# The up products of two feed-forward layers as seven block products in place of eight

## Chip, cores and metric

One Trainium2 (trn2) chip, one core. The metric is the device time of one execution in microseconds; lower is better. The engines are TensorE (PE; its weight loads are listed as PEld), VectorE (DVE), ScalarE (ACT), GpSimd (POOL) and SyncE (SP, which only issues loads here).

## What is computed

A transformer over 512 tokens with 1024 features: two attention layers, each followed by a feed-forward part, then a hybrid layer of several branches with its own feed-forward part, in fp32. The change lies in the feed-forward parts of the first two layers:

```python
def sq_relu_mlp(h, w_up, w_down):
    return jnp.square(jax.nn.relu(h @ w_up)) @ w_down
# per layer: x = x + sq_relu_mlp(rmsnorm(x, g_mlp[l]), w_up[l], w_down[l])
# h: 512 x 1024, w_up: 1024 x 4096, w_down: 4096 x 1024, fp32
```

## The kernel before

The stream x is kept transposed in SBUF (xT: 8 chunks of 128 features, 512 tokens each). Every product is made of three matmuls in a rounded fp32 format (fp32r), for precision: both operands are split into a high half (the value rounded) and a low half (the remainder), and high x high, high x low and low x high are added in PSUM (matmul3, lines 540 to 544). The stationary operand is a 128x128 block of the weights, the moving one 512 tokens of a chunk.

**Weights** come in units, listed in one plan in the order of their use. A unit of the large matrices is 2048 columns per partition: 8 chunks of 128 rows by 256 output features. SP loads a unit into one of two raw buffers (load_unit, line 492) as soon as the unit two places back is split. ACT writes the high half (line 519), DVE the low half (line 528), each into one of two split buffers, which are free when PE has finished the unit two places back. ACT and DVE work through the plan at places written out by hand: round_upto and split_upto stand between their other work.

**A layer** (mlp_tensor, mlp_scalar, mlp_vector, mlp_pool, lines 1519 to 1584) goes through the 4096 hidden features in four blocks s=0..3 of 1024. An up block is four units, that is eight tiles of 128 hidden features x 512 tokens, one PSUM bank each, 24 matmuls of 512 columns a tile. DVE takes a tile out of PSUM with relu times rstd (line 1564), POOL squares it (line 1584), ACT writes the high half of the hidden chunk (line 1540) and DVE the remainder (line 1553). The down block of four units follows; DVE adds its tiles onto xT (line 635). There are two hidden buffers, used in turn. The norm's factor per token, rstd, is not in h: its h halves (lines 643 and 648) are x times the gain, and rstd comes in behind the product. It is found meanwhile: ACT squares the chunks, POOL adds them up, PE sums over partitions (tensor_stream_total) and spreads the root (tensor_stream_factor).

**The opening.** The last product of the attention part (a_o or b_o) ends with a unit whose two tiles are made chunk by chunk, so that h's chunks 0 to 5, which overwrite its input, can be written as they come free (scalar_stream_open and vector_stream_open with released true, lines 666 and 685). The first up unit is made chunk by chunk too, and waits for each low half.

PSUM has 8 banks, taken in turn; each engine runs its own program in order and waits on semaphores. POOL and DVE run most of their instructions on SBUF operands; which of them read PSUM is seen by "bank" in the rows.

Of the kernel before, what the change touches and what calls it, by code (L numbers as in the profile page):

```python
# [101 lines left out]
UNIT_COLUMNS = 2048  # L102

# [225 lines left out]
def build_program(nc, a, out):  # L329
    with ExitStack() as ctx:  # L330
# [55 lines left out]
        mlp_hidden, mlp_squares = [], []  # L386
        for layer in range(2):
# [8 lines left out]
            mlp_hidden.append([pair(f"hidden{layer}{n}", NC, T, scope=layer_scope) for n in range(2)])  # L396
            view = open_room(f"mlp_room{layer}", 2, layer_scope)
            mlp_squares.append([view(n * T, T) for n in range(2)])
# [42 lines left out]
        raw_in = [signal(f"weight_in{n}") for n in range(2 * N_RAW)]  # L441
        skew_out, bias_in, misc_in, dn_in, out_done = (signal(n) for n in ("skew_out", "bias_in", "misc_in", "dn_in", "out_done"))
# [10 lines left out]

        def unit_shape(u):
            _, _, kc, ranges, _ = plan[u][1]
            return kc, sum(c1 - c0 for c0, c1 in ranges)

        def lay_out(units, slots):
# [3 lines left out]
            for u in units:  # L462
                kc, width = unit_shape(u)
                size = 1 if kc * width <= half_columns else 2
# [9 lines left out]
        raw_at, raw_before = lay_out(range(len(plan)), N_RAW)  # L474
        split_at, split_before = lay_out(halved, N_SPLIT)
# [8 lines left out]
        def split_flat(u, half):  # L484
            kc, width = unit_shape(u)
            return unit_pair[half][:, split_at[u]:split_at[u] + kc * width]
# [5 lines left out]
        def load_unit(sp, u):  # L492
            w, r0, kc, ranges, _ = plan[u][1]
            for v in raw_before[u] + ([u - 2 * N_RAW] if u >= 2 * N_RAW else []):
                if plan[v][1][4]:
# [14 lines left out]

        def round_upto(act, u):

            while act.units <= min(u, len(plan) - 1):
                v = act.units
                if plan[v][1][4]:
                    act.wait_ge(*raw_in[v % (2 * N_RAW)].when("unit", v))
                    for before in split_before[v]:
                        act.wait_ge(*tile_full.when("unit", before))
                    act.e.activation(split_flat(v, 0), raw_flat(v), ACT.Copy).then_inc(*rounded.mark(("unit", v)))  # L519
                act.units += 1  # L520

        def split_upto(dve, u):

            while dve.units <= min(u, len(plan) - 1):
                v = dve.units
                if plan[v][1][4] and split_by(v) is split:
# [158 lines left out]
        def vector_stream_open(dve, st, name, per, gain, released, after=None):  # L685
# [16 lines left out]
            for c in range(NC - 2, NC):  # L702
                vector_stream_low(dve, st, c, gain)
# [2614 lines left out]
```

## Time and profile before

| | |
|---|---|
| Time, median of 3 runs | 2288.02 us (2287.29 to 2290.5) |
| Profiled execution, span | 2287.4 us |
| PE busy | 98%, 10869 matmuls |
| DVE, ACT, POOL busy | 49%, 37%, 18% |
| w_up and w_down loads, 1 MB each | 5.1 to 5.4 us to landing |
| HBM traffic | 86 GB/s over the span |

The profile is of one execution; its span (first to last instruction) stands 0.6 us under the median of the times. "Busy" is the time in which at least one instruction of an engine was under way. Matmuls overlap, so the distance between two starts, not the duration, tells what one costs. "x<-y" names what an instruction writes and reads; L and a number is the line of the kernel. A row "xN" in a timeline merges N neighbours, with their time together.

### The profile page before, as it was taken

How to read it: one execution, taken by the hardware profiler on the slowest of the kernel's cores; microseconds unless marked ns; L12 is line 12 of the kernel's file. 1: busy time of each engine (PE TensorE's matmuls, PEld its weight loads, DVE VectorE, ACT ScalarE, POOL GpSimd, SP SyncE). 2: the span in 40 equal slices, each digit the busy share in tenths (PEclk: the TensorE clock that was granted, in tenths of full speed). 3: DMA queues.
4: the chain of work that ended last, by engine and by line, in shares of the span. 5: the costliest groups of instructions: out<-in, count | busy, mean ns of one | idle time of the engine just before them, and what ended most of it. 6: DMA issues, size and time to landing. Idle time of an engine off the chain costs nothing.

```text
span 2287.4 us, 26145 instructions
## 1 busy us (share of the span) xinstructions
PE 2245.5 (98%) x10869; PEld 1830.4 (80%) x10869; DVE 1115.6 (49%) x1725; ACT 855.4 (37%) x1284; POOL 401.5 (18%) x352
## 2 busy tenths in 40 slices
PE   7899999999999999999999999999999999999998
PEld 6468888888876678888888878888888888888887
DVE  3874433434236644344346676553333446465553
ACT  5664221223225633222134474542322343233343
POOL 0561110112200012001032303332101211000020
PEclk9899999999999999999999999999999999999999
DMA  4203223222360022222345512224355233333331
GB/s 160 82 4 126 93 92 111 92 92 97 99 200 24 1 92 92 94 92 92 101 88 93 47 37 61 53 47 74 63 104 93 92 92 92 111 92 99 95 110 56
DMA packets 222660, 196.30 MB, mean 86 GB/s; under 512 B 7704, under 2 KB 216036, under 8 KB 222413
## 3 DMA queue, kind: packets, MB, share of 16 engines
q1 hardware_dynamic: 220573, 189.08, 31.2%
q0 software_dynamic: 1936, 5.53, 0.7%
q8 instruction: 86, 1.41, 0.3%
q14 instruction: 33, 0.27, 0.0%
q10 hardware_dynamic: 32, 0.01, 0.0%
HBM read 192.49 MB, written 4.74 MB: 86 GB/s over the span
## 4 chain that ended last, share of the span: by engine, by line
PE 90%; DVE 5%; ACT 3%; DMA 1%; issue 1%; POOL 1%; SPq 0%; DVEq 0%; POOLq 0%; ACTq 0%
PE bank L542 24%; PE bank L544 24%; PE bank L543 24%; PE bank L2434 5%; PE bank L2620 2%; PE bank L865 2%; PE bank L1762 1%; PE bank L716 1%; PE bank L726 1%; DVE dsa_latents L1219 1%; DVE small L1217 1%; DVE weight_lo L528 1%; PE bank L1637 0%; PE bank L849 0%; DVE hybrid_step L2549 0%
## 5 line engine op out<-in xcount | busy, mean ns | idle before, releaser
L542 PE MATMUL bank<-h_hi,weight_hi 128*128 128x512 f32 (+1 forms) x1568 | 616.5, 393 | 4.7 <-DVE h_lo L648 3.6
L544 PE MATMUL bank<-h_hi,weight_lo 128*128 128x512 f32 (+1 forms) x1568 | 612.9, 391 | 0.0
L543 PE MATMUL bank<-h_lo,weight_hi 128*128 128x512 f32 (+1 forms) x1568 | 612.7, 391 | 0.0
L528 DVE TENSOR_TENSOR weight_lo<-weight_raw,weight_hi 128x2048 fp32r<-128x2048 f32 (+3 forms) x179 | 378.5, 2115 | 358.8 <-ACT weight_hi L519 358.7
L519 ACT ACTIVATE weight_hi<-weight_raw 128x2048 fp32r<-128x2048 f32 (+3 forms) x182 | 318.1, 1748 | 336.8 <-PE bank L544 312.8
L542 PEld LDWEIGHTS bank<-h_hi,weight_hi 128*128 128x128 f32 (+1 forms) x1568 | 294.8, 188 | 68.3 <-issue 7.3
L544 PEld LDWEIGHTS bank<-h_hi,weight_lo 128*128 128x128 f32 (+1 forms) x1568 | 294.6, 188 | 63.4
L543 PEld LDWEIGHTS bank<-h_lo,weight_hi 128*128 128x128 f32 (+1 forms) x1568 | 294.8, 188 | 61.4
L542 PE MATMUL bank<-hidden_hi,weight_hi 128*128 128x512 f32 x512 | 202.0, 394 | 0.0
L544 PE MATMUL bank<-hidden_hi,weight_lo 128*128 128x512 f32 x512 | 200.8, 392 | 0.0
L543 PE MATMUL bank<-hidden_lo,weight_hi 128*128 128x512 f32 x512 | 199.0, 389 | 0.0
L635 DVE TENSOR_TENSOR xT<-bank,xT 128x512 f32<-128x512 f32 x112 | 77.1, 690 | 223.7 <-PE bank L544 223.7
L1584 POOL TENSOR_TENSOR mlp_room<-mlp_room 128x512 f32<-128x512 f32 x64 | 86.1, 1347 | 524.5 <-DVE mlp_room L1564 524.5
L1540 ACT ACTIVATE hidden_hi<-mlp_room 128x512 fp32r<-128x512 f32 x64 | 40.5, 633 | 245.5 <-POOL mlp_room L1584 245.5
L664 POOL TENSOR_TENSOR norm_scratch<-norm_scratch 128x512 f32<-128x512 f32 x35 | 46.1, 1318 | 398.3 <-ACT norm_scratch L656 397.9
L544 PEld LDWEIGHTS bank<-hidden_hi,weight_lo 128*128 128x128 f32 x512 | 96.1, 188 | 22.5
L543 PEld LDWEIGHTS bank<-hidden_lo,weight_hi 128*128 128x128 f32 x512 | 96.1, 188 | 21.3
L542 PEld LDWEIGHTS bank<-hidden_hi,weight_hi 128*128 128x128 f32 x512 | 96.4, 188 | 19.1
L1564 DVE SCALAR_TENSOR_TENSOR mlp_room<-bank,norm_scratch 128x512 f32<-128x512 f32 x64 | 43.9, 689 | 101.5 <-PE bank L544 95.7
L2434 PE MATMUL bank<-h_hi,weight_hi 128*128 128x512 f32 x208 | 83.9, 403 | 0.9 <-DVE weight_lo L528 0.9
L2434 PE MATMUL bank<-h_hi,weight_lo 128*128 128x512 f32 x208 | 83.1, 400 | 0.0
L2434 PE MATMUL bank<-h_lo,weight_hi 128*128 128x512 f32 x208 | 83.0, 399 | 0.0
(424 smaller groups left out, 3118.6 us busy)
## 6 DMA issues: line engine op xcount, KB each, us to landing
weight_raw<-in_w_down SPq DMA_DIRECT2D x40, 1024.0 KB, 5.1
weight_raw<-in_w_up SPq DMA_DIRECT2D x32, 1024.0 KB, 5.4
weight_raw<-in_w_up SPq DMA_DIRECT2D x44, 512.0 KB, 5.1
weight_raw<-in_w_in SPq DMA_DIRECT2D x20, 1024.0 KB, 9.0
weight_raw<-in_w_in SPq DMA_DIRECT2D x24, 512.0 KB, 7.6
weight_raw<-in_w_kv_shared SPq DMA_DIRECT2D x6, 1024.0 KB, 4.9
weight_raw<-in_w_branch SPq DMA_DIRECT2D x6, 1024.0 KB, 5.0
weight_raw<-in_a_w_o SPq DMA_DIRECT2D x4, 1024.0 KB, 5.4
```

The costliest lines, as they stand in the source:

```text
L519: act.e.activation(split_flat(v, 0), raw_flat(v), ACT.Copy).then_inc(*rounded.mark(("unit", v)))
L528: dve.e.tensor_tensor(split_flat(v, 1), raw_flat(v), f32(split_flat(v, 0)), ALU.subtract).then_inc(*split.mark(("unit", v)))
L542: pe.e.matmul(o, w[0], x[0], start=start, stop=False)
L543: pe.e.matmul(o, w[0], x[1], start=False, stop=False)
L544: return pe.e.matmul(o, w[1], x[0], start=False, stop=stop)
L635: dve.e.tensor_tensor(xT[:, tile, :], banks.of(*name, tile), xT[:, tile, :], ALU.add).then_inc(*st.dve.mark(name + (tile,), ("x", tile)))
L664: pool.e.tensor_tensor(scratch[0], scratch[0], square_buffer(c), ALU.add).then_inc(*st.pool.mark(("part", c)))
L865: done = pe.e.matmul(bank[:, n * P:T], value_tile(n), self.turned[j % 2][:, n, n * P:T], start=first and n == 0, stop=last and n == NT - 1)
L1564: dve.e.scalar_tensor_tensor(squares[n % 2], banks.of("up", layer, s, c), 0.0, rstd, ALU.max, ALU.mult).then_inc(*st.dve.mark(("relu", s, c)))
L1584: pool.e.tensor_tensor(buf, buf, buf, ALU.mult).then_inc(*st.pool.mark(("squared", s, c)))
L2434: done = pe.e.matmul(banks.of(*item), w[part == 2], x[part == 1], start=i == 0, stop=i == 23)
L2620: done = pe.e.matmul(bank[:, tiles[t]], lhs(t), rhs(t), start=True, stop=True)
```

## The change

Two chunks of w_up's rows and two tiles of its columns form a 2x2 matrix of blocks, and two chunks of h with two halves of the tokens (256 each, "early" and "late") another. The product of the two, eight block products, is made with seven and sums of blocks (a form of Strassen's algorithm with shared sums). It holds for 15 of the 16 up units of each layer; the first (s=0, n=0) stays as it was.

- **PE** (fast_unit) makes per unit seven products p1, p2, p5, p6, p4, p3, p7 in this order, each 4 pairs of chunks x 3 matmuls of 256 columns. p6 and p7 are added onto p1's bank, p3 onto p5's, in PSUM (matmul3 with onto). p6 waits until ACT has taken p1 out, p3 until p5 is taken, p7 until p6 is taken.
- **Weights.** A fast unit has four parts of 1024, 1024, 512 and 1024 columns (two raw blocks; two sums; one raw block; two sums), each rounded by ACT and split by DVE into a half slot, which is free when that part of the unit before is used up. The sums are made by POOL (pool_sums: four additions of 512 columns a unit), at fixed places between its other work: after unit 0 of a block for unit 2, after unit 1 for unit 3, after unit 3 for the first two of the next block.
- **Tokens.** Four combinations of each pair of h's chunks are made once a layer during the opening (scalar_fast_open, vector_fast_open), with high and low halves.
- **Behind the product.** ACT takes p1, p5, p6 and p4 out of PSUM, DVE adds p2, p3 and p7 from PSUM onto them, and makes relu(x) times x in one instruction; POOL multiplies by rstd, which now holds 1/(mean of squares + eps), with no root; ACT and DVE write the hidden halves as before. The first unit's relu and square are ACT's.
- There is one hidden buffer in place of two, and the rounding and splitting calls (round_behind, split_behind) name the last part whose slots must be free.
- The scratch for POOL's DMA descriptors is set to 8192.

The diff's core:

```diff
+        def pool_sums(pool, u):
+            before = fast[fast.index(u) - 1] if u != fast[0] else None
...
+            pool.wait_ge(*raw_in[u % (2 * N_RAW)].when("unit", u))
+            if before is not None:
+                pool.wait_ge(*split.when("unit", before, 1))
+            pool.e.tensor_tensor(s1, blocks[:, 1, 0], blocks[:, 1, 1], ALU.add).then_inc(*sums.mark())
+            pool.wait_ge(*sums.last())
+            pool.e.tensor_tensor(s2, s1, blocks[:, 0, 0], ALU.subtract).then_inc(*sums.mark((u, 0)))
+            if before is not None:
+                pool.wait_ge(*split.when("unit", before, 3))
+            pool.wait_ge(*sums.last())
+            pool.e.tensor_tensor(s4, blocks[:, 0, 1], s2, ALU.subtract).then_inc(*sums.mark())
+            pool.e.tensor_tensor(s3, blocks[:, 0, 0], blocks[:, 1, 0], ALU.subtract).then_inc(*sums.mark((u, 1)))
...
+        def fast_unit(pe, layer, s, n, before, st, meanwhile=None):
...
+            def add(bank, part, m, operand, start, *marks):
+                for p in range(NC // 2):
+                    done = matmul3(pe, bank[:, 0:HALF], fast_columns(u, part, m, p), operand(p), start and p == 0, p == NC // 2 - 1,
+                                   not start)
+                done.then_inc(*tile_full.mark(*marks))
...
+            pe.wait_ge(*split.when("unit", u, 0))
+            add(first, 0, 0, lambda p: stream(p, 0, late), True, tag + ("p1",))
...
+            add(bank, 0, 1, lambda p: stream(p, 1, late), True, tag + ("p2",), ("unit", u, 0))
...
+            pe.wait_ge(*split.when("unit", u, 1))
+            pe.wait_ge(*before.dve.when("combined_lo", NC // 2 - 1))
+            add(second, 1, 0, lambda p: combined(p, 0), True, tag + ("p5",))
+            pe.wait_ge(*st.act.when(*tag, "p1"))
+            add(first, 1, 1, lambda p: combined(p, 1), False, tag + ("p6",), ("unit", u, 1))
...
+            pe.wait_ge(*split.when("unit", u, 2))
+            add(bank, 2, 0, lambda p: combined(p, 3), True, tag + ("p4",), ("unit", u, 2))
+            pe.wait_ge(*split.when("unit", u, 3))
+            pe.wait_ge(*st.act.when(*tag, "p5"))
+            add(second, 3, 0, lambda p: stream(p, 1, early), False, tag + ("p3",))
+            pe.wait_ge(*st.act.when(*tag, "p6"))
+            add(first, 3, 1, lambda p: combined(p, 2), False, tag + ("p7",), ("unit", u, 3))
...
+        def mlp_scalar(act, layer, st, before, scalar_close):
...
+                    round_behind(act, unit_items[u][0] - 1)
+                    if (s, n) != (0, 1) and n:
+                        high(s, 2 * n - 2)
...
+                    take(tag, "p1", "a", buf[:, 0, HALF:T])
...
+                    elif n:
+                        high(s, 2 * n - 1)
+                    round_behind(act, unit_items[u][0])
...
+                    take(tag, "p5", "b", buf[:, 1, 0:HALF])
+                    take(tag, "p6", "a", buf[:, 0, 0:HALF])
+                    round_behind(act, unit_items[u][1])
+                    take(tag, "p4", "d", buf[:, 1, HALF:T], tag + ("d",))
+                    round_behind(act, unit_items[u][2])
...
+        def mlp_vector(dve, layer, st, vector_close):
...
+                    split_behind(dve, unit_items[u][0] - 1)
+                    if (s, n) == (0, 2):
+                        remainder(0, 0)
+                        remainder(0, 1)
+                    if n and (s, n) != (0, 1):
+                        remainder(s, 2 * n - 2)
+                    add(tag, "p2", "c", "p1", buf[:, 0, HALF:T], [tag + ("c",)])
+                    if n and (s, n) != (0, 1):
+                        remainder(s, 2 * n - 1)
+                    for part in range(3):
+                        split_behind(dve, unit_items[u][part])
+                    add(tag, "p3", "b", "p6", buf[:, 0, 0:HALF], [tag + ("b",)])
+                    relu_square(s, 2 * n)
+                    add(tag, "p7", "a", "p4", buf.rearrange("q i (b t) -> q i b t", b=2)[:, 1], [tag + ("a",)])
+                    relu_square(s, 2 * n + 1)
...
         def mlp_pool(pool, layer, before, st):
...
-                    pool.e.tensor_tensor(buf, buf, buf, ALU.mult).then_inc(*st.pool.mark(("squared", s, c)))
+                    x = squares[c // 2 % 2][:, c % 2, :]
+                    pool.wait_ge(*(st.dve.when("relu", s, c) if s or c > 1 else st.act.when("up_square", c)))
+                    pool.e.tensor_tensor(x, x, rstd, ALU.mult).then_inc(*st.pool.mark(("squared", s, c)))
+                    if c % 2:
+                        k = s * UPS + c // 2
+                        for ahead in {0: (k + 2,) if s else (), 1: (k + 2,), 2: (), 3: (k + 1, k + 2)}[c // 2]:
+                            if ahead <= len(ups):
+                                pool_sums(pool, ups[ahead - 1])
```

## Rows read from the trace of the kernel before

**Rows 1.** The page: engines over the span, and the granted TensorE clock in 40 slices
```profile
PE 2245.5 (98%) x10869; PEld 1830.4 (80%) x10869; DVE 1115.6 (49%) x1725; ACT 855.4 (37%) x1284; POOL 401.5 (18%) x352
...
PEclk9899999999999999999999999999999999999999
```

**Rows 2.** The page: chain that ended last, by engine and by line
```profile
PE 90%; DVE 5%; ACT 3%; DMA 1%; issue 1%; POOL 1%; SPq 0%; DVEq 0%; POOLq 0%; ACTq 0%
...
PE bank L542 24%; PE bank L544 24%; PE bank L543 24%; PE bank L2434 5%; PE bank L2620 2%; PE bank L865 2%; PE bank L1762 1%; PE bank L716 1%; PE bank L726 1%; DVE dsa_latents L1219 1%; DVE small L1217 1%; DVE weight_lo L528 1%; PE bank L163
```

**Rows 3.** Timeline of PE: start us, length us, engine, line, operation
```profile
302.23 0.40 PE L542 MATMUL bank<-h_hi,weight_hi 128*128 128x512 f32 x1
...
345.80 0.40 PE L542 MATMUL bank<-hidden_hi,weight_hi 128*128 128x512 f32 x1
```

**Rows 4.** Timeline of PE, key/value stage: first of 96 matmuls, and the one behind them
```profile
599.34 0.28 PE L542 MATMUL bank<-weight_hi,h_hi 128*128 128x256 f32 x1
...
610.85 0.40 PE L542 MATMUL bank<-h_hi,weight_hi 128*128 128x512 f32 x1
```

**Rows 5.** Timeline of PE: first matmul of the down block that ends at 302.23
```profile
258.26 0.40 PE L542 MATMUL bank<-hidden_hi,weight_hi 128*128 128x512 f32 x1
```

**Rows 6.** Groups by form (count | busy us, mean ns | idle us), and a load (KB, us)
```profile
L519 ACT ACTIVATE weight_hi<-weight_raw 128x2048 fp32r<-128x2048 f32 x146 | 278.5, 1908 | 334.9 <-PE bank L544 311.8 <-DMA weight_raw<-in_b_w_in 16.1 <-DMA weight_raw<-in_a_w_o 5.2
...
L519 ACT ACTIVATE weight_hi<-weight_raw 128x1024 fp32r<-128x1024 f32 x29 | 30.5, 1056 | 0.1
...
L1540 ACT ACTIVATE hidden_hi<-mlp_room 128x512 fp32r<-128x512 f32 x64 | 40.5, 633 | 245.5 <-POOL mlp_room L1584 245.5
...
L857 ACT ACTIVATE nsa_room<-bank 128x256 f32<-128x256 f32 x16 | 6.2, 385 | 0.0
...
L528 DVE TENSOR_TENSOR weight_lo<-weight_raw,weight_hi 128x2048 fp32r<-128x2048 f32 x145 | 334.3, 2306 | 343.3 <-ACT weight_hi L519 343.1
...
L528 DVE TENSOR_TENSOR weight_lo<-weight_raw,weight_hi 128x1024 fp32r<-128x1024 f32 x27 | 33.3, 1237 | 8.4 <-ACT weight_hi L519 8.4
...
L2888 DVE TENSOR_TENSOR hybrid_step<-hybrid_kept,bank 128x256 f32<-128x256 f32 x6 | 2.5, 422 | 8.1 <-PE bank L2821 8.0
...
L3102 POOL TENSOR_TENSOR ffn_room<-ffn_room 128x512 f32<-128x512 f32 x22 | 28.4, 1291 | 302.2 <-DVE ffn_room L3084 302.2
...
L1737 POOL TENSOR_TENSOR compression<-compression,params 128x496 f32<-128x496 f32 x8 | 12.1, 1552 | 14.7 <-DVE compression L1701 14.7
...
weight_raw<-in_w_up SPq DMA_DIRECT2D x32, 1024.0 KB, 5.4
```

**Rows 7.** Timelines of POOL and DVE where they meet
```profile
954.08 1.04 POOL L1584 TENSOR_TENSOR mlp_room<-mlp_room 128x512 f32<-128x512 f32 x1 [48.03 <-DVE mlp_room L1564]
...
259.07 0.68 DVE L1553 TENSOR_TENSOR hidden_lo<-mlp_room,hidden_hi 128x512 fp32r<-128x512 f32 x1
...
259.23 1.42 POOL L1584 TENSOR_TENSOR mlp_room<-mlp_room 128x512 f32<-128x512 f32 x1 [2.57 <-DVE mlp_room L1564]
...
1637.34 4.60 POOL L2922 TENSOR_TENSOR hybrid_kept<-hybrid_kept,hybrid_step 128x512 f32<-128x512 f32 x2 [4.27 <-DVE hybrid_kept L2912]
...
1638.00 2.77 DVE L528 TENSOR_TENSOR weight_lo<-weight_raw,weight_hi 128x2048 fp32r<-128x2048 f32 x1
...
1806.64 0.68 DVE L2973 TENSOR_TENSOR h_lo<-merge_room,h_hi 128x512 fp32r<-128x512 f32 x1
...
1807.24 0.69 DVE L2990 TENSOR_TENSOR merge_room<-bank,merge_room 128x512 f32<-128x512 f32 x1
...
1807.84 1.20 DVE L2973 TENSOR_TENSOR h_lo<-merge_room,h_hi 128x512 fp32r<-128x512 f32 x1
...
1806.81 3.39 POOL L3006 TENSOR_TENSOR merge_room<-merge_room 128x512 f32<-128x512 f32 x2 [25.16 <-DVE merge_room L2990]
```

**Rows 8.** Timelines at the opening of layer 0's feed-forward: DVE, then PE
```profile
213.92 1.43 DVE L648 SCALAR_TENSOR_TENSOR h_lo<-xT,params,h_hi 128x512 fp32r<-128x512 f32 x2
...
224.60 0.48 PE L542 MATMUL bank<-h_hi,weight_hi 128*128 128x512 f32 x1
```

More of the change, by code:

```diff
@@ L494, in load_unit @@
             for v in raw_before[u] + ([u - 2 * N_RAW] if u >= 2 * N_RAW else []):
-                if plan[v][1][4]:
+                if v in fast:
+                    sp.wait_ge(*split.when("unit", v, 2))
+                    sp.wait_ge(*sums.when(v, 1))
+                elif plan[v][1][4]:
                     sp.wait_ge(*split_by(v).when("unit", v))
@@ new lines, in fast_columns, with round_item @@
+        def fast_columns(u, part, n, p):
+            at = split_at[u, part] + (4 * n + p) * P
+            return [unit_pair[half][:, at:at + P] for half in range(2)]
+        def round_item(act, item):
+            u, part = item
+            if u in fast and part % 2:
+                act.wait_ge(*sums.when(u, part // 2))
+            else:
+                act.wait_ge(*raw_in[u % (2 * N_RAW)].when("unit", u))
+            for before in split_before[item]:
+                act.wait_ge(*tile_full.when(*item_name(before)))
+            if u in fast:
+                act.e.activation(part_operand(u, part, 0), part_source(u, part), ACT.Copy).then_inc(*rounded.mark(item_name(item)))
+            else:
+                act.e.activation(split_flat(u, 0), raw_flat(u), ACT.Copy).then_inc(*rounded.mark(item_name(item)))
@@ L1519, in mlp_tensor @@
         def mlp_tensor(pe, layer, before, st):
+            hid = mlp_hidden[layer]
             for s in range(D_FF // D):
[L1521 removed]
                 if s == 0:
[L1523 to L1527 removed]
@@ L1529, in mlp_scalar @@
-        def mlp_scalar(act, layer, st, scalar_close):
-            squares = mlp_squares[layer]
-            for s in range(D_FF // D):
-                hid = mlp_hidden[layer][s % 2]
-                for c in range(NC):
-                    round_upto(act, unit_of(("up", layer, s), c, 2) + 1)
-                    if s == 0 and c == 0:
-                        scalar_stream_factor(act, st, unit_at["up", layer, 0, 2])
-                    act.wait_ge(*st.pool.when("squared", s, c))
-                    if s > 1:
-                        act.wait_ge(*tile_full.when("down", layer, s - 2, NC - 1))
-                    act.e.activation(hid[0][:, c, :], squares[(s * NC + c) % 2], ACT.Copy).then_inc(*st.act.mark(("hidden", s, c)))
+                    unit_by_chunk(pe, ("up", layer, 0), 0, 0, h_chunk, lambda t: (st.act, ("relu", t)), stream_ready(before))
@@ new lines, in mlp_tensor @@
+                    tensor_stream_total(pe, before, st)
+                for n in range(s == 0, UPS):
+                    fast_unit(pe, layer, s, n, before, st, (lambda: tensor_stream_factor(pe, st)) if (s, n) == (0, 1) else None)
+                source, ready = (lambda k: chunk(hid, k)), (lambda k: (st.dve, ("hidden", s, k)))
+                freed = lambda t: (st.dve, ("down", layer, s, t))
+                unit_by_chunk(pe, ("down", layer, s), 0, 0, source, freed, ready)
+                for t in range(2, NC):
+                    product_tile(pe, ("down", layer, s, t), unit_of(("down", layer, s), t, 2), t % 2, source, freed(t), None, t % 2 == 1)
@@ L1572, in mlp_vector @@
+                        if c and c % 2 == 0:
+                            split_behind(dve, item_at[unit_at["down", layer, s, c // 2 - 1], 0])
                         if s:
@@ L3267, in start @@
             engine = Engine(e)
-            engine.units = 0
+            engine.item = 0
             return engine
```

313 lines of the change are left out of this document (236 added, 77 removed).

## The prediction

> **What bounds the kernel now.** Read the page first: TensorE (PE) is busy for 98% of the span at full granted clock, and every other engine for under half of it [rows 1]. The chain that ended last says the same in another way: 90% of it is PE work, and three lines of matmuls (542 to 544) hold 72% [rows 2]. So a microsecond of PE work removed is a microsecond gained, as long as nobody makes PE wait. What a matmul costs must not be read from its duration (0.39 us), since matmuls overlap; the distance between starts counts. The up block s=1 of layer 0 begins at 302.23 and the down block behind it at 345.80 [rows 3]: 43.57 us for 192 matmuls of 512 columns, 0.2269 us each, with no gap. Layer 1 is built the same way. All durations are from the profiled execution (span 2287.4 us, 0.6 us under the 2288.02 us median); I add differences to the median.
>
> **Term 1, matmuls removed.** A unit is 256 columns of w_up with 8 chunks of 128 rows. Before: 2 tiles x 8 chunks x 3 = 48 matmuls of 512 columns, 10.89 us. After: 7 products x 4 chunks x 3 = 84 matmuls of 256 columns. The work falls by an eighth, but each weight load now serves half the columns. The same 256-column form runs in the key/value stage: 96 of them from 599.34 to 610.85 [rows 4] are 0.1199 us each, not the 0.1135 of a half. So a unit takes 84 x 0.1199 = 10.07 us, 0.82 less. 30 units are fast (15 per layer: the first of a layer stays plain): 24.6 us. Bounds: at 0.1135 the units take 9.53 us and the gain is 40.7 us; at 0.1211 (the 1% by which the down block [rows 5], 43.97 us for 192, is slower than the up block) it is 21.5 us. I take the measured 0.1199, the nearest row.
>
> A rule to weigh against these rows is in the Trainium skill, TensorE: Matmul & The Clock Gate, section Back-to-back issue gap: spacing N/2.4 + 2.5 ns, thus 109 and 216 ns. By it the estimate for this term would be 30 x (48 x 0.216 - 84 x 0.109) = 36 us. The trace disagrees at both sizes (120 and 227 ns).
>
> **Term 2, the other engines inside a unit.** From here a unit is 10.07 us and a product 1.44. Prices [rows 6, 7]: ACT rounds 1024 columns in 1.06 and 2048 in 1.91, writes a hidden chunk in 0.63, takes 256 columns of PSUM in 0.39. DVE splits 2048 in 2.29, 1024 in 1.22 (1.24 mean), does 512 in 0.69, adds 256 from PSUM in 0.42. POOL adds 512 in 1.29.
> - Weights: 3 roundings of 1024 and one of 512 for one of 2048; ACT in all 3 x 1.06 + 0.62 + 4 x 0.39 + 2 x 0.63 = 6.6 us of 10.07. ACT alone would be hidden.
> - DVE: splits 3 x 1.22 + 0.69, two remainders and two relu-squares 2.8, adds 0.42 + 0.69: 8.3 us. Alone hidden too.
> - POOL: two scalings by rstd, and four weight sums, 6 x 1.29 = 7.7 us. The page's nearest dearer row (line 1737: 496 elements, 1.55) is the upper bound, 9.3.
> - Loads: one MB per unit as before, 5.4 us to landing [rows 6], asked for at least a unit ahead: nothing. SP waits also for POOL's sums, which stand half a unit before the split that it waited for anyway: nothing.
>
> **Term 3, POOL against DVE.** The two do not run beside each other when DVE reads two SBUF operands. In [rows 7] a POOL square alone takes 1.04 us; with such a DVE instruction begun 0.16 us earlier, 1.42: it stands still until that one ends. At 1637.34 two POOL products (2.58 alone) take 4.60, because DVE's split slips in between, and the split takes 2.77 in place of 2.29: it got its turn 0.48 late, 1.14 after POOL began. At 1806.81 they alternate: DVE's remainder of 1806.64 lets POOL in at about 1807.2, and the next remainder, issued at 1807.84, takes 1.20 in place of 0.68, so it got its turn at 1808.36. One POOL instruction holds the operand path some 1.18 us, a DVE instruction its time less about 0.12. DVE reading PSUM and SBUF (1807.24, 0.69) is not held.
>
> Now add the holders in a unit with sums: POOL 6 x 1.18 = 7.1; DVE splits 3 x 1.10 + 0.57, remainders 2 x 0.57, relu-squares 2 x 0.6 = 6.2. 13.3 us, and with one PSUM add (0.42) and the hand-overs 13.9, where PE needs 10.07. The sums are not in every unit: line by line, POOL does them after unit 0 of a block (for unit 2), after unit 1 (for unit 3), none after unit 2, and those for the next block in the down part, where there is room. So of four units two have a cycle of 13.9.
>
> Followed through one block s>0 (t=0 at its first matmul; names of the diff): in unit 0 ACT takes p4 until 7.8 and rounds the 512 part until 8.5, DVE splits it until 9.2 and adds p3 (visible at 8.8), so the relu-square of tile 0 begins at 9.65, of tile 2 at 9.65 + 13.9 = 23.55, of tile 4 at 37.45. ACT's taking of p1 stands in its queue behind the high half of the chunk before, so it ends 0.69 + 1.29 + 0.63 + 0.39 + 0.15 of hand-overs = 3.15 later: 26.7 and 40.6. And p6 may not be added onto p1's bank before that.
> - Unit 2 starts at 20.14; p6 due 24.46, goes at 26.75: stall 2.3. Then p3 (due 29.6) waits for the taking of p5, behind high(3) and a rounding, at 30.65: 1.1.
> - Unit 3 starts at 33.6; p6 due 37.9, goes at 40.65: 2.75.
> - Down 0 needs a whole 2048 split whose slots are free after p6 of unit 3 only. Undisturbed: 5.92 + 0.39 + 1.91 + 2.29 + 0.3 = 10.8 after the unit's start, 0.7 late. Here ACT reaches the rounding at 43.9, so 48.35 against 46.4: 1.95.
> Sum 8.1 us of stalls, against 43.57 - 4 x 10.07 = 3.3 gained: +4.8 us a block, six such blocks +28.8. Down itself has its next split with two us to spare, and hidden chunks in time.
>
> Block s=0 has three fast units (gain 2.5). Its opening adds, per pair of chunks, four DVE operations of 256 and a remainder of 1024 (2.9 us) and a rounding. Before, the last low halves end at 215.35 and the second unit starts at 224.60 [rows 8]: 9.2 us of cover, of which the next split takes 2.3. From tile 5's residual at 202.9 DVE now has two pairs (5.8), the plain split (2.3), eight low halves (5.7), two residuals (1.4) and the first fast split (1.2), POOL four sums and two parts (7.1): 23.5, to 226.4, or 225.0 where the residuals run beside POOL. I take 1.3 late. Tile 2's relu-square then begins at about 237.2, the next cycle has four remainders (+1.2), so tile 4's begins at 252.3, p1 is taken at 255.4, and unit 3, started at 247.0, is due with p6 at 251.3: 4.1 late. With 0.5 for p3 and 1.9 at down 0: 7.8 of stalls, +5.3, in two layers +10.6. The square root is gone (its table load was hidden: 0). One hidden buffer in place of two: the high half waits for a down block that ended 40 us before: 0. The smaller DMA scratch touches POOL's few transfers only, wanted 20 us later: 0.
>
> Sum: 28.8 + 10.6 = +39 us, **2327 us**. Bounds of this mechanism: if a relu-square reading one buffer twice does not hold the path (no row shows it), each cycle is 1.2 shorter and later stalls shrink by about 2.5 a block, -20: 2307; if POOL's sums cost 1.55, +1 per cycle, +20: 2347.
>
> **Rivals.**
> (a) Faster, by plain arithmetic: POOL and DVE share after all, or my order of turns is too strict (POOL's sums slip into gaps). Then a cycle fits into 10.07 or the 1.2 to 2 us of slack before p6. It decides at a cycle of about 11.5 us. Left: 24.6 - 8 x 0.7 (down 0) = 19: 2269; with the upper bound of term 1, 2276 with some late p6; with the lower one 2260. For: DVE has 1.7 us free per unit, POOL idles in half of them. Against: [rows 7], four places.
> (b) Nothing to measure: the path is partly shared, cycles near 12.2, stalls 3 us a block eat the 24.6: 2281 to 2293.
> (c) The products do not do what the diff says, or the 256-column form costs half (40.7) while the path binds: PE is faster by 0.54 a unit, but the chain of 13.9 is not: only what lies ahead of unit 1 is gained, 0.5 to 1 us a block: 2321, inside the forecast's own range.
>
> **Numbers.** The path binds as computed: 0.62, with 0.05 for (c) beside it. Rival (a) 0.24; (b) 0.09. Its own range for the likeliest is 2300 to 2348. Since both signs are open the whole range must reach into (a): 2268 to 2346. About 0.2% (4.6 us) is what a measurement of this kernel can tell from none: faster 0.26, same 0.06, slower 0.68.
>
> **What would show it.** Right: 256-column starts 0.12 us apart inside a product; POOL sums of mean 1.7 to 2.1 us; PE idle ahead of p6 with ACT's taking of p1 as releaser, in units 2 and 3 of each block and not in 0 and 1; up blocks s>0 of 48 us. DVE splits of 1024 with means near 1.8. Wrong: up blocks near 41 us with only the down 0 gap of 0.7 (then rival a), POOL instructions that stay at 1.3 beside DVE's, or PE stalls in unit 0, where no sum runs.

## The result, and the profile of the changed kernel

The changed kernel takes **2329.86 us** (median of 4 runs, 2329.49 to 2330.23) against 2288.54 us of the kernel before in the same comparison (4 runs): ratio 1.0181, 95% interval 1.0166 to 1.0195. It is slower by 41 us; 39 were forecast (2327). The profiled execution spans 2328.4 us, 41.0 more than the one of before, so it can stand for the runs.

The page of the changed kernel: the engines over the span, then the chain that ended last (it answers to [rows 1, 2]).
```profile
PE 2241.8 (96%) x11949; PEld 1876.9 (81%) x11949; DVE 1360.7 (58%) x1941; ACT 958.3 (41%) x1516; POOL 634.8 (27%) x472
...
PE 75%; DVE 12%; ACT 5%; POOL 4%; issue 3%; DMA 1%; SPq 0%; POOLq 0%; DVEq 0%; ACTq 0%
```
TensorE is busy for 4 us less than before, over a span 41 us longer. The chain shows where the rest went: TensorE's share fell from 90% to 75%, and the other engines hold what it lost. The table of waits of TensorE (engine, line, releaser: us in total, times, longest) names the releasers:
```profile
PE bank L637 <- ACT mlp_room L1759: 31.3, 19, 2.5
PE bank L637 <- DVE weight_lo L582: 6.5, 6, 1.3
PE bank L637 <- DVE h_lo L743: 6.5, 3, 3.6
...
PE bank L637 <- DVE weight_lo L579: 4.2, 2, 2.1
```
Line 1759 is ScalarE's taking of a product from its bank. Its place in time is seen in the timeline of PE over up block s=2 of layer 0, from its first matmul to the first of the down block (columns: start, length, engine, line, operation, idle time before it and releaser):
```profile
402.19 0.28 PE L637 MATMUL bank<-h_hi,weight_hi 128*128 128x256 f32 x1
...
426.32 0.28 PE L639 MATMUL bank<-combined_hi,weight_lo 128*128 128x256 f32 x1
428.40 0.39 PE L637 MATMUL bank<-combined_hi,weight_hi 128*128 128x256 f32 x1 [1.80 <-ACT mlp_room L1759]
...
431.22 0.28 PE L639 MATMUL bank<-combined_hi,weight_lo 128*128 128x256 f32 x1
432.29 0.35 PE L637 MATMUL bank<-h_hi,weight_hi 128*128 128x256 f32 x1 [0.79 <-ACT mlp_room L1759]
...
439.39 0.28 PE L639 MATMUL bank<-combined_hi,weight_lo 128*128 128x256 f32 x1
442.07 0.39 PE L637 MATMUL bank<-combined_hi,weight_hi 128*128 128x256 f32 x1 [2.40 <-ACT mlp_room L1759]
...
447.81 0.28 PE L639 MATMUL bank<-combined_hi,weight_lo 128*128 128x256 f32 x1
449.41 0.47 PE L637 MATMUL bank<-hidden_hi,weight_hi 128*128 128x512 f32 x1 [1.32 <-DVE weight_lo L582]
```
The distances between starts (from the whole timeline; "..." stands for rows left out) tell the rest. The block takes 47.22 us where one of before took 43.57 [rows 3]. Starts lie 2.08 us apart ahead of p6 of unit 2, 1.07 ahead of its p3, 2.68 ahead of p6 of unit 3 and 1.60 ahead of down 0, where 0.12 would be a start without a wait. Units 0 and 1 have none. Without stalls a unit takes 9.95 us.

The chain behind these stalls is the one over GpSimd and VectorE. Timelines of POOL, then of DVE, between the relu-squares of tiles 2 and 4 (line 1826 is the relu-square, 1873 the scaling, 618 to 625 the four sums, 579 the splits):
```profile
414.36 2.21 POOL L1873 TENSOR_TENSOR mlp_room<-mlp_room,norm_scratch 128x512 f32<-128x512 f32 x1 [0.62 <-DVE mlp_room L1826]
416.54 1.74 POOL L618 TENSOR_TENSOR mlp_room<-weight_raw 128x512 f32<-128x512 f32 x1
418.36 1.63 POOL L620 TENSOR_TENSOR mlp_room<-mlp_room,weight_raw 128x512 f32<-128x512 f32 x1
420.13 2.09 POOL L624 TENSOR_TENSOR mlp_room<-weight_raw,mlp_room 128x512 f32<-128x512 f32 x1
422.18 2.27 POOL L625 TENSOR_TENSOR mlp_room<-weight_raw 128x512 f32<-128x512 f32 x1
```
```profile
411.66 0.69 DVE L1826 SCALAR_TENSOR_TENSOR mlp_room<-mlp_room 128x512 f32<-128x512 f32 x1
...
413.08 1.20 DVE L1826 SCALAR_TENSOR_TENSOR mlp_room<-mlp_room 128x512 f32<-128x512 f32 x1
...
418.75 2.31 DVE L579 TENSOR_TENSOR weight_lo<-weight_raw,weight_hi 128x1024 fp32r<-128x1024 f32 x1
421.12 2.19 DVE L579 TENSOR_TENSOR weight_lo<-mlp_room,weight_hi 128x1024 fp32r<-128x1024 f32 x1
423.23 1.78 DVE L579 TENSOR_TENSOR weight_lo<-weight_raw,weight_hi 128x512 fp32r<-128x512 f32 x1
...
425.37 0.69 DVE L1826 SCALAR_TENSOR_TENSOR mlp_room<-mlp_room 128x512 f32<-128x512 f32 x1
```
A 1024 split takes 2.2 to 2.3 us where it took 1.24 alone [rows 6], a 512 split 1.78 in place of 0.69, and a sum 1.6 to 2.3 in place of 1.29. The two engines take turns. From relu-square to relu-square it is 13.71 us, then 13.68; 13.9 was forecast, and TensorE needs 9.95.

**Where the 41 us are.** The last down block of layer 1 ends 41.0 us later than before (1251.26 against 1210.22), so all of it lies ahead of that point. The six up blocks with s > 0 cost 47.16 to 47.48 in place of 43.57: 22 us. The stretch up to down 0 costs 8.7 us in layer 0 (266.95 against 258.26 [rows 5]) and 9.8 in layer 1 (933.27 against 903.65, counted from the end of the feed-forward part before): its opening 9.1, and 0.7 in the attention part between, which was not traced further. The eight down blocks are 44.04 in place of 43.97: 0.6.

### The profile page after: what moved, and what is told of

The parts are those of the page before. It is cut to its first block, busy times and chain, and to the rows that moved or that the text cites. A ratio compares the mean times of both kernels' runs of the same rounds, so it can differ in the third digit from the quotient of the medians.

```text
span 2328.4 us, 29114 instructions
## 1 busy us (share of the span) xinstructions
PE 2241.8 (96%) x11949; PEld 1876.9 (81%) x11949; DVE 1360.7 (58%) x1941; ACT 958.3 (41%) x1516; POOL 634.8 (27%) x472
## 4 chain that ended last, share of the span: by engine, by line
PE 75%; DVE 12%; ACT 5%; POOL 4%; issue 3%; DMA 1%; SPq 0%; POOLq 0%; DVEq 0%; ACTq 0%
PE bank L637 20%; PE bank L639 19%; PE bank L638 19%; PE bank L2728 5%; DVE weight_lo L579 3%; PE bank L2914 2%; POOL mlp_room L1873 2%; PE bank L1040 2%; DVE weight_lo L582 1%; PE bank L2056 1%; PE bank L891 1%; DVE mlp_room L1826 1%; ACT weight_hi L570 1%; PE bank L901 1%; POOL mlp_room L618 1%
## 5 line engine op out<-in xcount | busy, mean ns | idle before, releaser
L637 PE MATMUL bank<-h_hi,weight_hi 128*128 128x512 f32 (+2 forms) x1448 | 534.0, 369 | 14.2 <-DVE h_lo L743 6.5
L639 PE MATMUL bank<-h_hi,weight_lo 128*128 128x512 f32 (+2 forms) x1448 | 529.7, 366 | 0.0
L638 PE MATMUL bank<-h_lo,weight_hi 128*128 128x512 f32 (+2 forms) x1448 | 529.4, 366 | 0.0
L582 DVE TENSOR_TENSOR weight_lo<-weight_raw,weight_hi 128x2048 fp32r<-128x2048 f32 (+3 forms) x149 | 315.0, 2115 | 266.0 <-ACT weight_hi L570 265.8
L570 ACT ACTIVATE weight_hi<-weight_raw 128x2048 fp32r<-128x2048 f32 (+3 forms) x152 | 261.0, 1718 | 217.4 <-PE bank L639 193.2
L637 PEld LDWEIGHTS bank<-h_hi,weight_hi 128*128 128x128 f32 (+1 forms) x1448 | 275.7, 190 | 62.2 <-issue 10.5
L637 PE MATMUL bank<-combined_hi,weight_hi 128*128 128x256 f32 x480 | 142.3, 296 | 28.9 <-ACT mlp_room L1759 28.9
L639 PE MATMUL bank<-combined_hi,weight_lo 128*128 128x256 f32 x480 | 140.3, 292 | 0.0
L1873 POOL TENSOR_TENSOR mlp_room<-mlp_room,norm_scratch 128x512 f32<-128x512 f32 x64 | 106.5, 1665 | 124.0 <-DVE mlp_room L1826 124.0
L638 PE MATMUL bank<-combined_lo,weight_hi 128*128 128x256 f32 x480 | 140.2, 292 | 0.0
L637 PEld LDWEIGHTS bank<-combined_hi,weight_hi 128*128 128x128 f32 x480 | 96.4, 201 | 32.1 <-ACT mlp_room L1759 32.1
```

What stands on the lines that cost most here:

```text
L570: act.e.activation(split_flat(u, 0), raw_flat(u), ACT.Copy).then_inc(*rounded.mark(item_name(item)))
L582: dve.e.tensor_tensor(split_flat(u, 1), raw_flat(u), f32(split_flat(u, 0)), ALU.subtract).then_inc(*split.mark(item_name(item)))
L637: pe.e.matmul(o, w[0], x[0], start=start, stop=False, skip_group_check=onto)
L638: pe.e.matmul(o, w[0], x[1], start=False, stop=False, skip_group_check=onto)
L639: return pe.e.matmul(o, w[1], x[0], start=False, stop=stop, skip_group_check=onto)
L1873: pool.e.tensor_tensor(x, x, rstd, ALU.mult).then_inc(*st.pool.mark(("squared", s, c)))
```

## The experiments

Theory T: GpSimd's instructions and VectorE's with two SBUF operands exclude each other, and with four sums and two scalings in a cycle that chain is longer than TensorE's unit. R1: the 256-column products themselves. R2: the order in ScalarE's queue. R4: the length of GpSimd's queue, without any exclusion. Where a text below says that the output is not the reference's, the sums are left out or cut, and the run serves for time alone.

**The sums made tiny.**
```
             s4, s3 = (part_source(u, 3)[:, n] for n in range(2))
+            if before is not None and plan[before][0][1] == plan[u][0][1]:
+                s1, s2, s3, s4 = (x[:, 0:1] for x in (s1, s2, s3, s4))
+                blocks = blocks[:, :, :, 0:1]
```


> The changed kernel with GpSimd's weight sums cut to one column in all units but the first of each layer (the other columns are left stale, so the output is not the reference's); every wait and every TensorE, VectorE and ScalarE instruction stays. Theory T (the sums and VectorE's two-operand splits exclude each other, and that sets the 13.7 us cycle): the stalls ahead of p6, p3 and down 0 go, up blocks of s > 0 fall from 47.2 to about 40 (4 x 9.95), and the openings lose some 3 us each: 6 x 7.2 + 2 x 3 = 49, so 2280 us, 2272 to 2290. Rival R1 (the 256-column products themselves are slow): 2325 to 2330. Rival R2 (ScalarE's order: taking p1 stands behind the rounding of the finished tile, whatever GpSimd does): 2305 to 2325.

Measured 2282.25 us (ratio to the kernel before 0.9969, interval 0.9957 to 0.998). The cut leaves one chunk of four, 128 elements and not one column, so a sum still takes 0.65 to 0.95 us. Even so the loss is gone, with every TensorE and ScalarE instruction in place: R1 and R2 fall. Up blocks with s > 0 take 40.9 us.

**The sums replaced by fills of the same length.**
```
+            def add_or_fill(o, a, b, op):
+                if not fills:
+                    return pool.e.tensor_tensor(o, a, b, op)
+                pool.e.memset(o, 0.0).then_inc(*sums.mark())
+                pool.wait_ge(*sums.last())
+                return pool.e.memset(o, 0.0)
...
-            pool.e.tensor_tensor(s1, blocks[:, 1, 0], blocks[:, 1, 1], ALU.add).then_inc(*sums.mark())
+            add_or_fill(s1, blocks[:, 1, 0], blocks[:, 1, 1], ALU.add).then_inc(*sums.mark())
...
```


> As the run with tiny sums, but in place of each sum GpSimd writes zeros into the same 128x512 buffer twice: GpSimd stays busy and its queue stays long, but the instructions read nothing from SBUF (output not the reference's: the sums are left out). Theory T with exclusion as the mechanism: VectorE's splits fall to their time alone (1.08 us for 1024 columns) and the stalls go as with tiny sums, 2275 to 2290 us. Rival R4 (it is the length of GpSimd's queue ahead of the scalings, not the exclusion): if the two fills take 1.2 to 1.8 us as a sum does, 2315 to 2330.

Measured 2282.78 us (0.9972, 0.9961 to 0.9984). This is the run that tells exclusion from queue length. Timelines of POOL and then DVE in the cycle that had run at 13.7 us:
```profile
404.26 0.52 POOL L620 MEMSET mlp_room<- 128x512 f32 x1
...
408.30 0.53 POOL L622 MEMSET mlp_room<- 128x512 f32 x1
```
```profile
405.98 1.23 DVE L579 TENSOR_TENSOR weight_lo<-weight_raw,weight_hi 128x1024 fp32r<-128x1024 f32 x1 [0.17 <-ACT weight_hi L568]
407.67 1.23 DVE L579 TENSOR_TENSOR weight_lo<-mlp_room,weight_hi 128x1024 fp32r<-128x1024 f32 x1 [0.47 <-ACT weight_hi L568]
408.81 0.69 DVE L579 TENSOR_TENSOR weight_lo<-weight_raw,weight_hi 128x512 fp32r<-128x512 f32 x1
```
The eight fills keep GpSimd at work from 404.26 to 408.83, 4.6 us (four sums alone: 4 x 1.18 = 4.7), and VectorE's splits beside them take their time alone (1.23 us; the 1.08 of the expectation is no time that a row shows). The cycle, with its two scalings still on GpSimd, is 10.46 us and the block 40.75. So the cost is in what GpSimd reads, not in that it is busy: R4 falls. The Trainium skill (SBUF — State Buffer, section Who interferes with whom) says that a VectorE instruction with two SBUF inputs contends with a GpSimd instruction that reads SBUF and not with one that only writes it; by that rule, the trace agrees on both halves (2.2 us beside a sum, 1.23 beside a fill).

**ScalarE takes p1 first.**
```
-                    if (s, n) != (0, 1) and n:
-                        high(s, 2 * n - 2)
...
                     take(tag, "p1", "a", buf[:, 0, HALF:T])
+                    if (s, n) != (0, 1) and n:
+                        high(s, 2 * n - 2)
```


> The changed kernel with ScalarE taking p1 before it rounds the first tile of the unit before (full computation). Rival R2 (ScalarE's order is what costs): the stalls ahead of p6 go (4.7 us per block) and nothing takes their place, about 2290 to 2300 us. Theory T (the cycle over GpSimd and VectorE is 13.7 us whatever ScalarE's order): the p6 stalls shrink, but the waits come back ahead of p3, p7, the next unit's banks or the first down tile; half or more of the 28 us stays: 2312 to 2330 us.

Measured 2327.52 us (1.0169, 1.0154 to 1.0185): nothing gained. Timeline of PE in block s=2:
```profile
401.11 0.28 PE L637 MATMUL bank<-h_hi,weight_hi 128*128 128x256 f32 x1
...
428.06 0.28 PE L639 MATMUL bank<-combined_hi,weight_lo 128*128 128x256 f32 x1
431.17 0.35 PE L637 MATMUL bank<-h_hi,weight_hi 128*128 128x256 f32 x1 [2.83 <-ACT mlp_room L1759]
...
442.62 0.28 PE L639 MATMUL bank<-combined_hi,weight_lo 128*128 128x256 f32 x1
443.90 0.36 PE L637 MATMUL bank<-h_hi,weight_hi 128*128 128x256 f32 x1 [1.00 <-ACT mlp_room L1759]
...
448.30 0.47 PE L637 MATMUL bank<-hidden_hi,weight_hi 128*128 128x512 f32 x1 [1.32 <-DVE weight_lo L582]
```
The wait ahead of p6 is gone and stands ahead of p3; the block is 47.19 us as before and the cycle 13.69. In the waits table the total for line 1759 is 31.3 us in both kernels. The releaser that the profile names was the end of the chain, not its cause.

**One sum more.**
```
             pool.e.tensor_tensor(s4, blocks[:, 0, 1], s2, ALU.subtract).then_inc(*sums.mark())
+            pool.e.tensor_tensor(s3, blocks[:, 0, 0], blocks[:, 1, 0], ALU.subtract).then_inc(*sums.mark())
+            pool.wait_ge(*sums.last())
             pool.e.tensor_tensor(s3, blocks[:, 0, 0], blocks[:, 1, 0], ALU.subtract).then_inc(*sums.mark((u, 1)))
```


> The changed kernel with GpSimd's last sum of each unit done twice (full computation). Theory T: in each block of s > 0 two cycles bind, in s = 0 one, and each grows by one more GpSimd instruction of 1.18 us alone to 1.8 us met: 14 x 1.18 to 14 x 1.8 = 17 to 25 us, so 2346 to 2355 us. Rivals R1 and R2 (GpSimd is not on the path): 2328 to 2332 us. R4 (queue length without exclusion): 14 x 1.18 = 17, 2346 us.

Measured 2347.16 us (1.0255, 1.024 to 1.0271), 17.3 us over the changed kernel, at T's lower end. R4 asked for the same time (2346), so this run shows that GpSimd is on the path and does not tell T from R4. A block grows by 1.9 us to 49.07, not by two whole sums (2.4 and more): the first stall grows by 1.24 us (432.39 to 435.71, 3.32), but the first cycle stays at 13.71 and only the second grows, to 14.3. Part of the extra sum falls where GpSimd would have waited for the next unit.

**The scaling moved behind the down products.** It takes two of the six GpSimd holds out of each cycle. It also moves GpSimd's wait for the relu-square into the branch, so the sums no longer stand behind that wait.
```
+        def scaled_behind(s):
+            return s < D_FF // D - 1
...
+                if scaled_behind(s):
+                    act.wait_ge(*(st.dve.when("relu", s, c) if s or c > 1 else st.act.when("up_square", c)))
+                else:
                     act.wait_ge(*st.pool.when("squared", s, c))
...
+                        dve.e.tensor_tensor(banks.of(*name, c), banks.of(*name, c), rstd, ALU.mult).then_inc(*st.dve.mark())
+                        dve.wait_ge(*st.dve.last())
                         vector_residual(dve, st, name, c)
...
-                    pool.wait_ge(*(st.dve.when("relu", s, c) if s or c > 1 else st.act.when("up_square", c)))
-                    pool.e.tensor_tensor(x, x, rstd, ALU.mult).then_inc(*st.pool.mark(("squared", s, c)))
+                    if not scaled_behind(s):
+                        pool.wait_ge(*st.dve.when("relu", s, c))
+                        pool.e.tensor_tensor(x, x, rstd, ALU.mult).then_inc(*st.pool.mark(("squared", s, c)))
```


> The changed kernel with the scaling by the token factor taken off GpSimd in the blocks s = 0 to 2: the hidden tiles go unscaled through ScalarE and VectorE, and VectorE multiplies each down tile by the factor in its PSUM bank before it adds it to the residual (8 more VectorE instructions of some 0.69 us per down part, each with one operand in PSUM). Block s = 3 keeps GpSimd's scaling. Full computation. Theory T (in the two bound cycles VectorE gives way to four sums and two scalings of 1.18 us each): the cycle falls from 13.7 by 2 x 1.18 and the hop over GpSimd, about 3.2 us, to some 10.5; the up blocks s = 1 and 2 of both layers (four) fall from 47.2 to 41 or 42, the openings' bound cycles lose 2 to 3 us, blocks s = 3 stay at 47.2: 4 x 5.7 + 2 x 2.5 = 28 us, 2302 us (2295 to 2312). If the sums alone, and not their sum with the scalings, made the cycle: 2322 to 2330. If VectorE's extra work in the down part comes to the fore, down parts over 44.1 us and 2310 or more.

Measured 2292.57 us (1.0015, 1.0006 to 1.0024): 37.3 us off the changed kernel, below the expected range. Up blocks s = 1 and 2 fell all the way to TensorE's own pace, 40.5 us, while s = 3, which kept the scaling and the wait, stayed at 47.18: the same kernel holds the comparison. The openings gave about 5 us each, twice what was expected. The 48 extra VectorE products in PSUM take 698 ns each and the down blocks stay at 44.03: they are hidden. How much is owed to the two holds and how much to the earlier sums was not tried apart. Timelines of POOL and DVE in block s=2 of layer 0, which begins at 390.25:
```profile
398.89 1.61 POOL L618 TENSOR_TENSOR mlp_room<-weight_raw 128x512 f32<-128x512 f32 x1 [1.65 <-DVE weight_lo L579]
```
```profile
399.71 1.33 DVE L1832 SCALAR_TENSOR_TENSOR mlp_room<-mlp_room 128x512 f32<-128x512 f32 x1
...
410.53 1.34 DVE L1832 SCALAR_TENSOR_TENSOR mlp_room<-mlp_room 128x512 f32<-128x512 f32 x1
```
The first sum starts 8.6 us into the block, ahead of the relu-square, where it started 14.4 in (416.54) in the changed kernel. From relu-square to relu-square it is 10.82 us for the 10.5 expected. The exclusion itself is still there (a relu-square beside a sum takes 1.33 for 0.69).

**The first split ahead of the last combination**, and both edits together.
```
+            round_behind(act, item_at[unit_of(name, NC - 1, per), 0])
             scalar_scaled(act, st, NC // 2 - 1, gain)
             scalar_combined(act, st, layer, NC // 2 - 1)
-            round_behind(act, item_at[unit_of(name, NC - 1, per), 0])
...
+            split_behind(dve, item_at[unit_of(name, NC - 1, per), 0])
             vector_combined(dve, st, layer, NC // 2 - 1, gain)
             vector_combined_low(dve, st, layer, NC // 2 - 1)
-            split_behind(dve, item_at[unit_of(name, NC - 1, per), 0])
```


> The changed kernel with, in both openings, the rounding and splitting of the first fast unit's first block moved ahead of the last combination of token halves (full computation). If the wait of p1 for that split (2.1 us in each opening) is the opening's own loss: p1 starts 2.1 us earlier, p5's wait for the combination is covered by p1 and p2, and 2 to 4 us are gained: 2326 to 2328 us. If the cycle over GpSimd and VectorE takes it back in the next unit: 2329 to 2330.

> The last two edits together (full computation): if they are independent, the sum of both gains, about 2298 us; if the opening's gain was swallowed by the bound cycle before and is not now, up to 2 us below that sum.

Measured 2331.24 us (1.0181, 1.0164 to 1.0198) and 2294.05 us (1.002, 1.001 to 1.0029). Both miss: the move gains nothing, whether the cycle binds (2329.86 without the move) or not (2292.57 without it). The timeline of PE of the first shows the wait in its new place. That trace is of an execution of 2335.61 us, 4.4 over the median, so only the place is read from it; the trace with both edits (2294.31 us) has the same wait of 2.64 us:
```profile
228.35 0.36 PE L637 MATMUL bank<-h_hi,weight_hi 128*128 128x256 f32 x1
...
234.10 1.77 PE L891 MATMUL bank<-const,small 128*128 128x128 f32 x8 [2.64 <-DVE small L1832]
```
p1 now starts without a wait, but the spreading of the token factor (line 891) waits 2.64 us for a reciprocal that stands in VectorE's queue behind the combination. I had not counted that one among what the move puts off.

**The scaling moved in all four blocks.** The edit of the scaling without its condition, in vector_residual itself; GpSimd's scaling and its wait are gone from every block, and the next layer's squares take another free buffer:
```
             dve.wait_ge(*tile_full.when(*name, tile))
+            if name[0] == "down":
+                dve.e.tensor_tensor(banks.of(*name, tile), banks.of(*name, tile), rstd, ALU.mult).then_inc(*st.dve.mark())
+                dve.wait_ge(*st.dve.last())
...
-                    x = squares[c // 2 % 2][:, c % 2, :]
-                    pool.wait_ge(*(st.dve.when("relu", s, c) if s or c > 1 else st.act.when("up_square", c)))
-                    pool.e.tensor_tensor(x, x, rstd, ALU.mult).then_inc(*st.pool.mark(("squared", s, c)))
...
-                act.e.activation(rstd if c else scratch[1], xT[:, c, :], ACT.Square, scale=final_gain(c)
+                act.e.activation(mlp_squares[1][0][:, 0, :] if c else scratch[1], xT[:, c, :], ACT.Square, scale=final_gain(c)
```

> As the kernel that scales behind the down products, but in all four blocks s of both layers (the last block's scaling too goes from GpSimd to VectorE in the PSUM banks; the next layer's squares take a free buffer in place of the one that held the token factor). Full computation. Theory T: the two up blocks that had still run at 47.2 us fall to 40.5 as the other six did: 2292.6 - 2 x 6.7 = 2279 us (2277 to 2284), 0.4% under the kernel before. Against it: in the closing of each layer the eight tiles that VectorE adds to the residual feed the next norm at once, and 8 x 0.7 us more on VectorE could come to the fore there: then up to 2290.

Measured **2281.09 us** (5 runs) against 2290.02 of the kernel before: ratio **0.9963**, 0.9949 to 0.9977. This version beats both kernels. Timeline of PE, block s=2 of layer 0:
```profile
389.89 0.28 PE L637 MATMUL bank<-h_hi,weight_hi 128*128 128x256 f32 x1
...
430.39 0.47 PE L637 MATMUL bank<-hidden_hi,weight_hi 128*128 128x512 f32 x1 [0.42 <-DVE weight_lo L582]
```
40.50 us, 3.07 under the block of before, with only the wait at down 0 left. All six blocks with s > 0 are so (40.50 to 40.52).

**The first sums later, and no sums at all.** With the steady blocks at TensorE's pace, the openings are the rest.
```
-                if late and c == NC - 2:
-                    late()
...
+            if late:
+                late()
```


> As the kernel that scales behind in all blocks (2281.1 us), with the sums of each layer's first fast unit behind GpSimd's last square sum, not ahead of it (full computation). They met VectorE's six h_lo instructions there (6.12 us against 4.27 in the kernel before). If that exclusion is the openings' loss and the second block of the unit is not needed before some 5 us after p1: up to 1.8 us per opening, 2277.5 us. If the sums now come too late for p5 or meet the combination and the splits of the same unit, the loss only moves: 2280 to 2285 us.

> As the kernel that scales behind in all blocks, with every sum replaced by two fills that read nothing (the sums are left out, so the output is not the reference's). It prices all exclusion that is left. Theory: steady blocks are already at TensorE's pace (40.5 us), so only the openings can gain, at most 2 x 2 us: 2277 to 2281 us. If steady blocks too fall below 40.5, something there was still hidden.

The first: 2282.18 us (0.9969, 0.9957 to 0.998), no gain. The waits for h_lo in the opening vanish and the one of p1 for its split grows from 2.1 to 4.4 us: the sums now meet the combination and its low half (2.32 us for 1.23). The second, which fills in place of every sum: 2272.05 us (0.9923, 0.9906 to 0.994), 9.0 under the version above, where at most 4 was expected. The steady blocks stay at 40.5; layer 0's down part begins at 258.13, 3.2 us earlier, and 0.1 before that of the kernel before. By the two traces, 8.2 us apart, 6.2 us of the gain are in the two openings; 0.4 lie in the attention part between and 1.6 behind the feed-forward parts, both unexplained. Down 0 begins at 258.13 here and at 266.95 in the changed kernel: the opening's 8.8 us go when the sums read nothing and the scaling is off GpSimd. What these two edits do to the order is in this figure too. What is left is small: three cheaper units should give 2.8 us, and a wait of 1.36 us for the first split and the one at down 0 keep most of it.

## Why the forecast was right, point by point

- **Term 1** (gain of TensorE): the form was priced well and a little too dear. 0.1199 us holds where h is the moving operand; with the combinations it is 0.118, and a unit is 9.95 us, not 10.07. In the best version a block gains 3.07 us including the 0.58 us left at down 0. The estimate of 36 us by the Trainium skill (TensorE: Matmul & The Clock Gate, section Back-to-back issue gap, whose formula is for a single matmul by itself) would have wanted 9.16 us per unit; no run here comes near.
- **Term 2** (other engines alone): held. With fills in place of the sums nothing but down 0 binds in a steady block (a start 0.92 us behind the last).
- **Term 3** (turns of GpSimd and VectorE): held in place and mechanism. Cycle 13.7 for 13.9; stalls 2.08, 1.07, 2.68 and 1.60 for 2.3, 1.1, 2.75 and 1.95, a block 47.2 for 48.35. The cheaper unit (0.5) and the shorter cycle account for the difference. 22 us for 28.8.
- The lower bound of this mechanism, that a relu-square reading one buffer twice does not hold the path, is refuted: at 413.08 it takes 1.20 us, beside a scaling of GpSimd from 412.43 to 413.73, where it took 0.69 alone at 411.66.
- **The opening was mis-sized**: +5.3 per layer forecast, 8.7 and 9.1 measured (and 0.7 between the layers). The first step that failed is "I take 1.3 late". Timeline of PE in layer 0's opening, then of DVE:
```profile
212.34 0.39 PE L639 MATMUL bank<-h_hi,weight_lo 128*128 128x512 f32 x1
214.10 0.47 PE L637 MATMUL bank<-h_hi,weight_hi 128*128 128x512 f32 x1 [1.38 <-DVE h_lo L743]
...
225.36 0.95 PE L885 MATMUL bank<-const,norm_scratch 128*128 128x1 f32 x8
228.42 0.42 PE L637 MATMUL bank<-h_hi,weight_hi 128*128 128x256 f32 x1 [2.12 <-DVE weight_lo L579]
...
247.63 0.39 PE L637 MATMUL bank<-combined_hi,weight_hi 128*128 128x256 f32 x1 [2.29 <-ACT mlp_room L1759]
...
259.62 0.39 PE L637 MATMUL bank<-combined_hi,weight_hi 128*128 128x256 f32 x1 [0.23 <-ACT mlp_room L1759]
...
266.95 0.47 PE L637 MATMUL bank<-hidden_hi,weight_hi 128*128 128x512 f32 x1 [1.32 <-DVE weight_lo L582]
```
```profile
209.54 2.73 DVE L582 TENSOR_TENSOR weight_lo<-weight_raw,weight_hi 128x2048 fp32r<-128x2048 f32 x1 [0.58 <-ACT weight_hi L570]
212.19 6.11 DVE L743 SCALAR_TENSOR_TENSOR h_lo<-xT,params,h_hi 128x512 fp32r<-128x512 f32 x6
...
221.96 0.58 DVE L826 TENSOR_TENSOR mlp_room<-norm_scratch 128x256 f32<-128x256 f32 x1 [0.85 <-ACT norm_scratch L809]
...
226.01 1.23 DVE L838 TENSOR_TENSOR combined_lo<-mlp_room,combined_hi 128x1024 fp32r<-128x1024 f32 x1 [1.12 <-ACT combined_hi L814]
227.15 1.22 DVE L579 TENSOR_TENSOR weight_lo<-weight_raw,weight_hi 128x1024 fp32r<-128x1024 f32 x1
```
The starts lie 1.76 and 3.06 us apart where 0.23 and 0.81 (a 512-column start, and the total of the token sums, in the trace of before) would do: 3.8 us late, not 1.3. My sum of both engines' times ran to 226.4, and I took less. The split ended at 228.37: the sum lacks VectorE's two waits for ScalarE (0.85 for the scaled tile, 1.12 for the rounded combination). And it looked at the end only: GpSimd's first four sums, from 206.3 to 215.1, met the plain split (2.73 for 2.29) and the six h_lo instructions (6.11 for 4.27 in the trace of before), right ahead of what TensorE wanted.
- **The rest of the opening came out otherwise too.** I had p6 of unit 3 late by 4.1 us, p3 by 0.5 and down 0 by 1.9. Measured by starts, p6 of unit 2 is late by 2.4, p6 of unit 3 by 0.4, down 0 by 1.5. With the 3.8 ahead these are 8.1 us for the 7.8 forecast: the sum of the stalls was right by luck, with its terms wrong. Less the 2.8 us that three units gain, they explain 5.3 of the 8.7. The other 3.4 are in no term of the prediction, and some 3.1 of them are the half-clock stretches told next.
- **Not foreseen**: TensorE's clock. In block s=1 of layer 0, a row of PE, and then windows of the opening and of that block (columns: window, us, busy time and count of PE, PEld, DVE, ACT, POOL, granted clock, DMA share, GB/s):
```profile
337.19 0.38 PE L637 MATMUL bank<-combined_hi,weight_hi 128*128 128x256 f32 x1 [1.80 <-ACT mlp_room L1759]
```
```profile
228.40:231.00 2.60, 2.58 (x13) 2.58 (x14) 1.61 (x3) 2.60 (x6) 1.28 (x1) 0.54 0.00 0
...
337.80:341.00 3.20, 3.20 (x18) 3.20 (x17) 3.20 (x4) 1.94 (x4) 3.12 (x3) 0.51 0.11 37
341.40:345.00 3.60, 3.60 (x33) 3.60 (x32) 3.55 (x2) 1.85 (x3) 3.46 (x3) 1.00 0.02 5
```
After TensorE had stood still for 1.80 us at 335.4, the granted clock falls to its lower level (1.2 GHz) from 337.9 to 341.3, and matmuls of 256 columns are 0.21 us apart, not 0.118. In block s=1 this costs nothing: the block takes 47.16 us with it, and block s=2, without it, 47.22, because the chain over the other engines sets the pace and waits shrink by as much: those ahead of p3 and down 0 are gone, and p6 of unit 3 waits 1.90 us for 2.40. In layer 0's opening some 3.1 us fall so (33 matmuls, 0.214 us apart for 0.12: p1 with the start of p2, and p4 with the start of p3 behind the wait at 247.63), and about as much in layer 1's. Whether they cost time there, or whether a wait behind them would have been longer by as much, was not tried by itself.
- **The rivals**: (a), 2269, lies near the kernel that has almost no exclusion left: the run with fills in all units and the scaling behind stands at 2272. (b) wanted cycles near 12.2 us; 13.7 were measured. (c)'s floor of 2321 was not tried.

Two errors cancel in part: steady blocks 7 us too dear, openings 7 us too cheap. The mechanism and its place in the steady blocks were right; that the total came within 3 us is in part luck.

## What to carry to other kernels

Before work is moved to GpSimd to relieve TensorE, add the two engines' SBUF-reading instructions with two operands into one queue, cycle by cycle and not over the span: VectorE at 58% and GpSimd at 27% looked free, and together they bound. Three reorderings gained nothing. What gained was fewer instructions that read SBUF on that path: fills, which only write, took the loss away by themselves, and so did a product in a PSUM bank in place of GpSimd's scaling (0.70 us on VectorE, also beside a sum), though that edit let the sums start earlier too. And a wait that the profile names ends a chain; follow it until the chain closes on itself before moving the instruction it names.

## What the hardware showed beyond what was expected

- Exclusion depends on GpSimd reading: beside fills of 0.53 us VectorE's splits took their time alone (1.23 us), beside sums 2.2 to 2.3.
- A VectorE instruction that reads the same SBUF buffer twice is held like one with two buffers (1.20 us for 0.69).
- 256-column products with the combinations as moving operand start 0.118 us apart, the same form on h 0.120. The cause is open.
- Half-clock stretches in the middle of a steady stream after stalls of about 2 us, in some blocks and not in others with stalls of the same length: after 2.40 us of standing at 439.7 none followed. What decides was not tried, and the cause is open.
